# Eight sample rows of an fp32 input projection, multiplied in four column groups of TensorE's array

## The chip, the cores and the metric

The kernel runs on one core of one Trainium2 chip. The metric is the device time of one execution in microseconds. The kernel before takes 5373.67 us, the median of three runs (5371.43 to 5373.96).

## The reference

One step of a decoder layer for 1024 prompt tokens and 8 sample tokens. This document is about its first large product, `z = h @ w_in`:

```python
h = rms_norm(x, norm1_g) * (1 + sc1) + sh1     # (1024 + 8) rows of 1024
z = h @ w_in                                   # 9744 columns, fp32
qa, ka, va, ra, alr, qb, kb, vb, gza, gzb = jnp.split(z, points, axis=-1)
```

The columns of `z` feed two token mixers; their outputs are merged and projected, and an expert retrieval follows. The eight sample tokens also get new key and value caches: the old caches, shifted by one row, and one new row. The whole is computed in fp32.

## The kernel before

The program runs through stages one after another: `modulation`, `norm_and_project`, the prompt's mixers, the sample's mixers, merge and route, and the experts. Every stage waits for the one ahead of it. The change touches the second half of `norm_and_project` alone.

The normalised rows lie transposed in SBUF as `hT`, 128 partitions by 8 chunks of the 1024 inputs by 1032 rows. `w_in` is worked through in 21 steps of 464 columns (W). Three buffers `win` (U = 3) take turns; seven rounds of three steps make the loop, and the first round is written out ahead of it. A step has nine row tiles: eight of 128 prompt rows and a ninth with the eight sample rows (t == TILES).

TensorE, for each step: it waits until the step's weights are loaded (`w_l`), then goes through the nine tiles. For a tile it waits until an older tile has been copied out of the PSUM bank (`evac`; three banks `pz`), and adds up eight products, one for each chunk. The stationary operand is a slice of `hT`, 128 columns of the array for a prompt tile and eight for the sample tile; the 464 weight columns stream past (line 389). At the end of the step it waits for its own last product and raises `used` (line 394).

ScalarE copies each tile from PSUM to a staging buffer `z_stage` (line 371). After the ninth tile it issues two stores to `z_scratch` in HBM: the eight prompt tiles (line 374, 1024 rows of 1856 bytes) and the sample rows (line 375, eight rows). It issues them from its own DMA queue, and while an issue lasts it copies nothing. Before a step it waits until the store that used the same staging buffer three steps earlier has landed (`zout`).

SP loads the weights of the next round (line 357), each when `used` says that a buffer is free. After every third load it issues one sample's shifted copy of the three caches (line 353): 508, 2044 and 8188 KB from HBM to HBM, in 16 pieces each. After the last load three such sets are left, so nine copies are issued in a row.

VectorE does nothing in this half of the stage.

Of the kernel before, what the change touches and what calls it, by code (L numbers as in the profile page):

```python
# [14 lines left out]
P = 128  # L15
D = 1024
KD = D // P
SEQ = 1024
TILES = SEQ // P
NS = 8  # L20
ROWS = SEQ + NS
# [29 lines left out]
def at_least(eng, sem, value):  # L51

    if not isinstance(value, int) or value > 0:
        eng.wait_ge(sem, value)
# [9 lines left out]
def first_then_loop(eng, n, body):  # L64

    body(0)
    with eng.Fori(1, n) as i:
        body(i)
# [176 lines left out]
def norm_and_project(k, misc):  # L245

    nc = k.nc
    W, U = WIN, WIN_BUFS
    STEPS = INW // W
    assert STEPS * W == INW and STEPS % U == 0  # L250
    x_in, sqs, steps, h_made, hps, hev = (k.sem("n1_" + n) for n in ("loaded", "squares", "steps", "h_made", "hT_psum", "hT_ready"))
    gm_s, root = k.sem("n1_gain_steps"), k.sem("n1_root")
    w_l = k.win_loaded
    prod, evac, used, zout = k.sem("z_product"), k.sem("z_evacuated"), k.sem("win_used"), [k.sem(f"z_stored{u}") for u in range(U)]
    with k.phase() as f:
        hT = f.sb("hT", [P, KD, ROWS])
        w = k.win
        wv = k.i["w_in"][0].rearrange("(k p) n -> p k n", p=P)
        with k.phase() as f1:
            xs = k.x_rows  # L260
            mods = f1.sb("n1_mod", [P, 2, 2, D])
            g = f1.sb("n1_g", [P, D])
# [3 lines left out]
            with nc.Block() as block:  # L266
                @block.sync
                def _(sp):
                    sp.dma_start(mods[:, 0, :, :].rearrange("p a d -> p (a d)"), k.mod[0:1, 0:2 * D].to_broadcast([P, 2 * D])).then_inc(x_in, 16)
                    sp.dma_start(mods[0:NS, 1, :, :].rearrange("p a d -> p (a d)"), k.mod[1:1 + NS, 0:2 * D]).then_inc(x_in, 16)  # L270
                    sp.dma_start(g[:, :], k.i["norm1_g"].to_broadcast([P, D])).then_inc(x_in, 16)

                def rows_of(i):
                    return NS if isinstance(i, int) and i == TILES else P

                def all_tiles(eng, body):

                    body(0, 0)
                    body(1, 1)
                    with eng.Fori(1, TILES // 2) as j:  # L280
                        for b in range(2):
                            body(2 * j + b, b)
                    body(TILES, 0)

                @block.scalar
                def _(act):
                    act.wait_ge(k.x_loaded, 32)
                    act.wait_ge(gm_s, 1)
                    for i in range(TILES + 1):
                        R = rows_of(i)  # L290
                        at_least(act, sqs, i - 1)
                        nc.scalar.activation(junk[0:R, i % 2, :], xs[0:R, i, :], ACT.Square, accum_out=ss[0:R, i:i + 1]).then_inc(sqs, 1)
                    act.wait_ge(steps, 2)
                    nc.scalar.activation(rs[:, :], ss[:, :], ACT.Sqrt).then_inc(root, 1)

                    def tile(i, b):
                        R = rows_of(i)
                        act.wait_ge(hps, i + 1)
                        nc.scalar.copy(hT[:, :, bass.ds(i * P, R)], pT[b][:, :, 0:R]).then_inc(hev, 1)
                    all_tiles(act, tile)  # L300

                @block.vector
                def _(dve):
                    nc.vector.memset(ss[:, :], 1.0).then_inc(gm_s, 1)
                    dve.wait_ge(x_in, 48)
                    dve.wait_ge(k.x_loaded, 32)
                    for n, R in ((0, P), (1, NS)):
                        nc.vector.scalar_tensor_tensor(out=mods[0:R, n, 1, :], in0=mods[0:R, n, 1, :], scalar=1.0, in1=g[0:R, :],
                                                       op0=ALU.add, op1=ALU.mult).then_inc(gm_s, 1)
# [30 lines left out]
        zst = [f.sb(f"z_stage{u}", [P, TILES + 1, W]) for u in range(U)]  # L340
        NBK = 3
        pz = [f.ps(f"z_ps{b}", [P, 512]) for b in range(NBK)]
        T1 = TILES + 1
        zp = k.z[0:SEQ, :].rearrange("(t p) n -> p t n", p=P)
        with nc.Block() as block:
            @block.sync
            def _(sp):
                def shift_caches(n):

                    for name, (width, _) in zip(("w128", "w512", "w2048"), GROUPS):  # L350
                        src = k.i["cache_kv_" + name][0, bass.ds(n, 1), 1:width].rearrange("n w a h d -> n (w a h d)")
                        dst = k.o["kv_" + name + "_sample"][0, bass.ds(n, 1), 0:width - 1].rearrange("n w a h d -> n (w a h d)")
                        sp.dma_start(dst.rearrange("n (p f) -> n p f", p=16), src.rearrange("n (p f) -> n p f", p=16)).then_inc(k.cachecopy, 16)
                with sp.Fori(1, STEPS // U) as j:
                    for u in range(U):
                        sp.wait_ge(used, j * U + u + 1 - U)
                        sp.dma_start(w[u][:, :, :], wv[:, :, bass.ds(j * (U * W) + u * W, W)]).then_inc(w_l[u], 16)
                    shift_caches(j)
                shift_caches(0)
                for n in range(STEPS // U, NS):  # L360
                    shift_caches(n)

            @block.scalar
            def _(act):
                def step(j):
                    for u in range(U):
                        at_least(act, zout[u], 32 * j)
                        for t in range(T1):
                            R = NS if t == TILES else P
                            act.wait_ge(prod, j * (U * T1) + u * T1 + t + 1)  # L370
                            nc.scalar.copy(zst[u][0:R, t, :], pz[t % NBK][0:R, 0:W]).then_inc(evac, 1)  # L371
                        act.wait_ge(evac, j * (U * T1) + (u + 1) * T1)
                        cols = bass.ds(j * (U * W) + u * W, W)
                        act.dma_start(zp[:, :, cols], zst[u][:, 0:TILES, :]).then_inc(zout[u], 16)
                        act.dma_start(k.z[SEQ:ROWS, cols], zst[u][0:NS, TILES, :]).then_inc(zout[u], 16)
                first_then_loop(act, STEPS // U, step)
                for u in range(U):
                    act.wait_ge(zout[u], 32 * (STEPS // U))

            @block.tensor  # L380
            def _(pe):
                def step(j):
                    for u in range(U):
                        pe.wait_ge(w_l[u], 16 * j + 16)
                        for t in range(T1):
                            R = NS if t == TILES else P
                            at_least(pe, evac, j * (U * T1) + u * T1 + t + 1 - NBK)
                            for c in range(KD):
                                last = nc.tensor.matmul(pz[t % NBK][0:R, 0:W], hT[:, c, t * P:t * P + R], w[u][:, c, :],  # L389
                                                        start=(c == 0), stop=(c == KD - 1))  # L390
                            last.then_inc(prod, 1)

                        nc.tensor.wait_ge(prod, j * (U * T1) + (u + 1) * T1)
                        pe.sem_inc(used, 1)
                first_then_loop(pe, STEPS // U, step)


# [1370 lines left out]
```

## Time and profile before

| | us |
|---|---|
| median of three runs | 5373.67 |
| span of the profiled execution | 5373.3 |
| TensorE busy in it | 4294.4 |
| input projection: first record to the end of the last | 152.95 to 1355.83 |

The profile is one execution, read by views: the page, busy time by stretch, groups of instructions by line and shape, a timeline of one engine, and the DMA queues in a stretch. PE is TensorE's products, PEld its weight loads, DVE VectorE, ACT ScalarE, SP the engine that issues most transfers; ACTq and SPq are the issues of DMAs. Each fp32 product of the code appears as two weight loads and two products. Products are pipelined: a record begins before the one ahead of it ends, so the distance between starts tells the pace. Queue q10 of the DMA view carries ScalarE's transfers, q1 those of SP.

### The profile page before, as it was taken

Reading aid. Unit: us, or ns where it says so; the run is one execution under the profiler, and the core shown is the slowest. Engines: PE = TensorE matmul, PEld = TensorE weight load, DVE = VectorE, ACT = ScalarE, POOL = GpSimd, SP = SyncE. Lnnn points to the kernel's source line nnn. Section 1 sums busy time; section 2 is a strip of 40 time slices with the busy share of each in tenths; the row PEclk is TensorE's granted clock in tenths of the full one; section 3 lists DMA queues with packets and bytes.
Section 4 is the critical chain, followed back from the end, with each engine's and each line's share of the span. In section 5 each row is a group of like instructions: output and inputs, shape, how many; then the busy total and the mean of one; then the engine's idle time right before and its main releaser. Section 6 shows DMA issues by size and latency. Waiting matters only on the chain. (4 is left out here: it accounts for less than half of the span.)

```text
span 5373.3 us, 34069 instructions
## 1 busy us (share of the span) xinstructions
PE 4294.4 (80%) x10904; PEld 1933.8 (36%) x10904; DVE 2306.1 (43%) x6223; ACT 854.3 (16%) x2151; POOL 1087.3 (20%) x1039
## 2 busy tenths in 40 slices
PE   6999999999657677888667777777777777877777
PEld 1444444444335433444223333333333333333332
DVE  1100000000344453887855555555555555555555
ACT  1100000000343201121101111111111111111111
POOL 0000000000000000000034444444434444334442
PEclk8999999999788778999879999999998999989999
DMA  8044244436534533111079999999999999999997
GB/s 279 30 166 139 73 151 139 167 117 214 166 127 147 181 118 124 49 59 42 10 309 421 421 421 421 421 421 421 421 420 415 421 418 418 416 421 416 413 421 308
DMA packets 283406, 1432.47 MB, mean 267 GB/s; under 512 B 25571, under 2 KB 97547, under 8 KB 147412
## 3 DMA queue, kind: packets, MB, share of 16 engines
q0 software_dynamic: 148896, 1082.36, 48.6%
q1 hardware_dynamic: 109862, 299.80, 16.3%
q10 hardware_dynamic: 24512, 48.68, 2.3%
q8 instruction: 63, 1.03, 0.1%
q14 instruction: 73, 0.60, 0.0%
HBM read 1352.64 MB, written 169.67 MB: 283 GB/s over the span
## 5 line engine op out<-in xcount | busy, mean ns | idle before, releaser
L1609 PE MATMUL ex_acc<-ex_UV,ex_diag 128*128 128x512 f32 x4096 | 1992.9, 644 | 604.8 <-ACT ex_diag L1636 604.7
L1693 DVE CUSTOM_DVE_ANT_0 ex_UV<-ex_UV,ex_h 128x1024 f32<-128x1024 f32 x1024 | 1193.8, 1222 | 1017.9 <-DMA ex_UV<-in_peer_uv,expert_idx 1017.9
L1609 PEld LDWEIGHTS ex_acc<-ex_UV,ex_diag 128*128 128x128 f32 x4096 | 822.6, 206 | 1775.2 <-issue 1774.6
L1576 POOL DMA_INDIRECT ex_UV<-in_peer_uv,expert_idx x1024 | 1077.2, 1052 | 1525.2 <-PE ex_acc L1609 1255.4
L389 PE MATMUL z_ps<-win,hT 128*128 128x464 f32 x3024 | 1186.7, 554 | 16.8 <-ACT z_stage L371 11.7
L389 PEld LDWEIGHTS z_ps<-win,hT 128*128 128x128 f32 x3024 | 538.3, 179 | 664.4 <-issue 647.8
L736 DVE TENSOR_TENSOR mx_x<-mx_G,mx_ab 128x512 f32<-128x512 f32 x8 | 5.5, 686 | 1225.7 <-PE mx_G L591 1225.7
L1632 ACT ACTIVATE ex_u<-ex_u 128x4 f32<-128x4 f32 x256 | 52.6, 206 | 2050.1 <-DVE ex_u L1488 2050.1
L1636 ACT ACTIVATE ex_diag<-misc,ex_w 128x128 f32<-128x128 f32 x1024 | 326.8, 389 | 118.1 <-DVE ex_w L1701 117.2
L1569 POOL DMA_INDIRECT ex_UV<-in_peer_uv,ex_idxT x8 | 7.6, 952 | 1347.9 <-DVE ex_idxT L1647 1345.7
L371 ACT COPY z_stage<-z_ps 128x464 f32<-128x464 f32 x189 | 102.8, 545 | 1101.0 <-PE z_ps L389 1075.1
L504 POOL DMA_DIRECT2D mx_masks<-table_masks x1 | 0.7, 711 | 1364.4 <-POOLq L138 1364.4
L1198 PE MATMUL rt_G<-rt_wO,rt_Tg 128*128 128x512 f32 (+1 forms) x288 | 146.3, 672 | 9.2 <-ACT rt_Tg L1255 9.2
L1198 PE MATMUL rt_G<-rt_wQ,rt_Tg 128*128 128x512 f32 (+1 forms) x288 | 127.2, 600 | 9.1 <-ACT rt_Tg L1255 9.1
L1198 PE MATMUL rt_G<-rt_wA,rt_Tm 128*128 128x512 f32 (+1 forms) x288 | 126.8, 599 | 2.3 <-DMA rt_wA<-in_w_branch_a 2.3
L601 PE MATMUL mx_T<-misc,mx_z 128*128 128x128 f32 x96 | 19.7, 340 | 116.9 <-ACT mx_o L711 116.9
L1198 PEld LDWEIGHTS rt_G<-rt_wO,rt_Tg 128*128 128x128 f32 (+1 forms) x288 | 58.1, 205 | 92.3 <-issue 80.7
L240 PE MATMUL mod_ps<-ada,cT 128*9 128x512 f32 x192 | 85.3, 608 | 0.4 <-DVE cT L218 0.4
L1693 DVE DVE_READ_ACCUMULATOR2_ANT ex_a<- 128x1 f32 x1024 | 85.1, 83 | 0.0
L1198 PE MATMUL rt_G<-rt_wB,rt_Tm 128*128 128x512 f32 (+1 forms) x144 | 69.1, 636 | 16.1 <-ACT rt_s L1303 16.1
L1198 PEld LDWEIGHTS rt_G<-rt_wQ,rt_Tg 128*128 128x128 f32 (+1 forms) x288 | 50.9, 179 | 79.8 <-issue 68.7
L1198 PEld LDWEIGHTS rt_G<-rt_wA,rt_Tm 128*128 128x128 f32 (+1 forms) x288 | 51.9, 181 | 75.5 <-issue 72.8
(317 smaller groups left out, 2643.0 us busy)
## 6 DMA issues: line engine op xcount, KB each, us to landing
out_kv_w_sample<-in_cache_kv_w SPq DMA_DIRECT2D x8, 8188.0 KB, 41.1
win<-in_w_in SPq DMA_DIRECT2D x21, 1856.0 KB, 10.0
z_scratch<-z_stage ACTq DMA_DIRECT2D x21, 1856.0 KB
ada<-in_ada_w SPq DMA_DIRECT2D x12, 2048.0 KB, 8.0
mx_z<-z_scratch SPq DMA_DIRECT2D x72, 256.0 KB, 3.6
ex_UV<-in_peer_uv,expert_idx POOLq DMA_INDIRECT x1024, 13.8
out_kv_w_sample<-in_cache_kv_w SPq DMA_DIRECT2D x8, 2044.0 KB, 16.7
mx_zg<-z_scratch SPq DMA_DIRECT2D x8, 1544.0 KB, 7.0
```

Source lines behind the costliest of these rows:

```text
L240: last = nc.tensor.matmul(pm[u][:, :], cT[:, c, :], w[u][:, c, :], start=(c == 0), stop=(c == KD - 1))
L371: nc.scalar.copy(zst[u][0:R, t, :], pz[t % NBK][0:R, 0:W]).then_inc(evac, 1)
L389: last = nc.tensor.matmul(pz[t % NBK][0:R, 0:W], hT[:, c, t * P:t * P + R], w[u][:, c, :], start=(c == 0), stop=(c == KD - 1))
L601: last = nc.tensor.transpose(T0[:, hc(h)], zt[b][:, 0, hc(h)], ident)
L736: nc.vector.tensor_tensor(heads(x[:, :]), heads(G[0][:, :]), ab[:, :].unsqueeze(2).to_broadcast([P, GH, P]), ALU.add).then_inc(s["x"], 1)
L1198: last = nc.tensor.matmul(G[0:R, bank + b, :], T[:, off + c, 0:R], w[:, c, b * 512:(b + 1) * 512], start=(c == 0), stop=(c == n - 1))
L1569: pool.indirect_dma_start(out=UV[HALF + n][:, :], out_offset=None, in_=uv_dram, in_offset=bass.IndirectOffsetOnAxis(ap=idxT[:, n:n + 1], a ...
L1576: pool.indirect_dma_start(out=UV[n % RING][:, :], out_offset=None, in_=uv_dram, in_offset=bass.IndirectOffsetOnAxis(ap=k.idx[:, n:n + 1], ...
L1609: last = nc.tensor.matmul(acc[i % 2][:, b, :], dg[:, n % RING, :], V[n % RING][:, b * 512:(b + 1) * 512], start=(j == 0), stop=(j == PER_T ...
L1632: nc.scalar.activation(uu[:, quad(q)], uu[:, quad(q)], ACT.Tanh, scale=GELU_C).then_inc(p["g_tanh"], 1)
L1636: nc.scalar.activation(dg[:, n % RING, :], ident, ACT.Copy, scale=w[:, n % RING:n % RING + 1]).then_inc(p["diag"], 1)
L1693: nc.vector.tensor_tensor_reduce(out=U[r], in0=U[r], in1=h2[i % 2][:, :], scale=1.0, scalar=0.0, op0=ALU.mult, op1=ALU.add, accum_out=a[:, ...
```

## The change

The sample tile is taken out of the loop over nine tiles. The step's 464 columns are cut into four quarters of 116. For each chunk, four products are issued with the same eight rows of `hT` as stationary operand, each with a quarter of the weight columns, and each writes to eight partitions of its own, from 0, 32, 64 and 96, in a PSUM tile `pq`. So each uses other 32 columns of the array. ScalarE copies all 128 partitions of `pq` by 116 columns at once, and issues four stores for the sample rows, one for each quarter, eight rows of 464 bytes each. The counts of `zout` grow from 32 to 80 a step. VectorE clears the three `pq` tiles once ahead of the steps; TensorE and ScalarE wait for that.

```diff
+        QW = W // 4
+        pq = [f.ps(f"z_sample_ps{u}", [P, QW]) for u in range(U)]
...
-                        at_least(act, zout[u], 32 * j)
-                        for t in range(T1):
-                            R = NS if t == TILES else P
+                        at_least(act, zout[u], 80 * j)
+                        for t in range(TILES):
                             act.wait_ge(prod, j * (U * T1) + u * T1 + t + 1)
-                            nc.scalar.copy(zst[u][0:R, t, :], pz[t % NBK][0:R, 0:W]).then_inc(evac, 1)
+                            nc.scalar.copy(zst[u][:, t, :], pz[t % NBK][:, 0:W]).then_inc(evac, 1)
+                        act.wait_ge(prod, j * (U * T1) + (u + 1) * T1)
+                        nc.scalar.copy(zst[u][:, TILES, 0:QW], pq[u][:, :]).then_inc(evac, 1)
                         act.wait_ge(evac, j * (U * T1) + (u + 1) * T1)
                         cols = bass.ds(j * (U * W) + u * W, W)
                         act.dma_start(zp[:, :, cols], zst[u][:, 0:TILES, :]).then_inc(zout[u], 16)
-                        act.dma_start(k.z[SEQ:ROWS, cols], zst[u][0:NS, TILES, :]).then_inc(zout[u], 16)
+                        for g in range(4):
+                            quarter = bass.ds(j * (U * W) + u * W + g * QW, QW)
+                            act.dma_start(k.z[SEQ:ROWS, quarter], zst[u][32 * g:32 * g + NS, TILES, 0:QW]).then_inc(zout[u], 16)
...
+            @block.vector
+            def _(dve):
+                for u in range(U):
+                    last = nc.vector.memset(pq[u][:, :], 0.0)
+                last.then_inc(pq_clear, 1)
...
-                        for t in range(T1):
-                            R = NS if t == TILES else P
+                        for t in range(TILES):
                             at_least(pe, evac, j * (U * T1) + u * T1 + t + 1 - NBK)
                             for c in range(KD):
-                                last = nc.tensor.matmul(pz[t % NBK][0:R, 0:W], hT[:, c, t * P:t * P + R], w[u][:, c, :],
+                                last = nc.tensor.matmul(pz[t % NBK][:, 0:W], hT[:, c, t * P:(t + 1) * P], w[u][:, c, :],
                                                         start=(c == 0), stop=(c == KD - 1))
                             last.then_inc(prod, 1)
+                        at_least(pe, evac, j * (U * T1) + u * T1 + T1 - NBK)
+                        for c in range(KD):
+                            for g in range(4):
+                                last = nc.tensor.matmul(pq[u][32 * g:32 * g + NS, :], hT[:, c, SEQ:ROWS], w[u][:, c, g * QW:(g + 1) * QW],
+                                                        start=(c == 0), stop=(c == KD - 1))
+                        last.then_inc(prod, 1)
...
+                pe.wait_ge(pq_clear, 1)
                 first_then_loop(pe, STEPS // U, step)
```

## Rows read from the trace of the kernel before

**Rows 1.** The page: span, and busy time of each engine.
```profile
span 5373.3 us, 34069 instructions
PE 4294.4 (80%) x10904; PEld 1933.8 (36%) x10904; DVE 2306.1 (43%) x6223; ACT 854.3 (16%) x2151; POOL 1087.3 (20%) x1039
```

**Rows 2.** Busy time by stretch: PE, PEld, DVE, ACT, POOL; clock, DMA share, GB/s.
```profile
1005.00:1176.00 171.00, 169.32 (x433) 76.92 (x434) 0.00 (x0) 14.85 (x28) 0.00 (x0) 1.00 0.38 131
```

**Rows 3.** TensorE's timeline in the projection: start, length in us, records.
```profile
209.63 56.38 PE L389 MATMUL z_ps<-win,hT 128*128 128x464 f32 x144 [0.30 <-PE z_ps L389]
266.31 56.38 PE L389 MATMUL z_ps<-win,hT 128*128 128x464 f32 x144 [0.30 <-PE z_ps L389]
...
1232.56 18.94 PE L389 MATMUL z_ps<-win,hT 128*128 128x464 f32 x48 [0.28 <-PE z_ps L389]
1259.35 39.80 PE L389 MATMUL z_ps<-win,hT 128*128 128x464 f32 x96 [7.85 <-ACT z_stage L371]
1299.43 56.40 PE L389 MATMUL z_ps<-win,hT 128*128 128x464 f32 x144 [0.28 <-PE z_ps L389]
```

**Rows 4.** SP's timeline: the next stage's first transfer.
```profile
1364.39 0.40 SPq L525 DMA_DIRECT2D mx_alr<-z_scratch  x1
```

**Rows 5.** Groups by line and shape: records, busy us, mean ns of one, idle before.
```profile
L389 PE MATMUL z_ps<-win,hT 128*128 128x464 f32 x2688 | 1053.9, 554 | 16.8 <-ACT z_stage L371 11.7 <-PE z_ps L389 4.6 <-PEq L266 0.6
L389 PE MATMUL z_ps<-win,hT 128*8 128x464 f32 x336 | 134.3, 552 | 0.0
```

**Rows 6.** Timeline of weight loads in the sample tile of one step.
```profile
657.46 0.09 PEld L389 LDWEIGHTS z_ps<-win,hT 128*8 128x8 f32 x1 [0.30 <-issue]
657.85 0.09 PEld L389 LDWEIGHTS z_ps<-win,hT 128*8 128x8 f32 x1 [0.30 <-issue]
```

**Rows 7.** Busy time by stretch, line 927 alone (sample stage): PE, PEld, clock.
```profile
1970.00:1975.00 5.00, 5.00 (x49) 4.12 (x47) 1.00 0.00 0
```

**Rows 8.** Instructions of line 927: duration in ns, shortest, median and longest.
```profile
L927 PEld LDWEIGHTS sm_upd_ps<-sm_kv,sm_pm x192: 89/90/133, 1959.9 to 1982.3; 128*8 128x8 f32 x192
L927 PE MATMUL sm_upd_ps<-sm_kv,sm_pm x192: 272/273/417, 1959.9 to 1982.4; 128*8 128x128 f32 x192
```

**Rows 9.** TensorE's timeline: eight transposes of eight rows, ahead of the projection.
```profile
151.73 0.66 PE L336 MATMUL hT_ps<-misc,n_h 8*128 8x8 f32 x8 [0.62 <-DVE n_h L325]
```

**Rows 10.** The same transposes with two larger ones: duration in ns, shortest, median, longest.
```profile
L336 PE MATMUL hT_ps<-misc,n_h x10: 200/202/364, 150.6 to 152.2; 8*128 8x8 f32 x8, 128*128 128x128 f32 x2
```

**Rows 11.** ScalarE's timeline around the start of the twentieth step.
```profile
1176.39 0.37 ACTq L375 DMA_DIRECT2D z_scratch<-z_stage  x1
...
1233.00 0.38 ACTq L374 DMA_DIRECT2D z_scratch<-z_stage  x1
1233.55 25.09 ACTq L375 DMA_DIRECT2D z_scratch<-z_stage  x1
```

**Rows 12.** ScalarE's timeline: the first copy of a step without that stall.
```profile
1011.88 0.55 ACT L371 COPY z_stage<-z_ps 128x464 f32<-128x464 f32 x1 [6.75 <-PE z_ps L389]
```

**Rows 13.** SP's timeline: the last nine cache copies.
```profile
1176.02 6.17 SPq L353 DMA_DIRECT2D out_kv_w_sample<-in_cache_kv_w  x9
```

**Rows 14.** Busy time by stretch, columns as in rows 2, while these copies run.
```profile
1176.00:1284.00 108.00, 99.87 (x250) 46.52 (x251) 0.00 (x0) 7.99 (x15) 0.00 (x0) 0.97 1.00 342
```

**Rows 15.** DMA queues, 1005 to 1062 us: packets, MB, share; an issue's time to landing.
```profile
q10 hardware_dynamic: 1056, 1.92, 8.7%
...
out_kv_w_sample<-in_cache_kv_w SPq DMA_DIRECT2D x1, 8188.0 KB, 41.0
```

**Rows 16.** DMA queues, 1175.5 to 1184.5 us: ScalarE's.
```profile
q10 hardware_dynamic: 419, 0.78, 22.1%
```

**Rows 17.** DMA queues, 1184.5 to 1258.64 us: ScalarE's.
```profile
q10 hardware_dynamic: 547, 1.02, 3.6%
```

**Rows 18.** TensorE's timeline in the prompt's mixers: products of changing shape.
```profile
1410.31 0.64 PE L670 MATMUL mx_G<-mx_zg,mx_attm 64*64 64x256 f32 x2
1410.88 0.65 PE L671 MATMUL mx_G<-mx_S,mx_qE 128*64 128x256 f32 x2
```

## What the change will do: the prediction

> **What bounds the kernel now.** I read the page first: one core, a span of 5373.3 us, TensorE busy 80% of it [rows 1]. That share is an average over stages; the change lies in one stage only, the input projection, so the next view is busy time by stretch inside it. In a stretch of 171 us (1005 to 1176) TensorE is busy for 169.32, at full granted clock, with the DMA engines at 0.38 and ScalarE at 15 us [rows 2]. This stage is bound by TensorE alone. TensorE's own timeline shows the shape: 21 steps of 144 records, a start every 56.68 us [rows 3]. Only the twentieth is longer: it starts at 1232.56, stops after three tiles, waits 7.85 us for ScalarE and lasts to 1299.43, 66.87 us. What releases the stage's end is the last step; the next stage's first transfers are issued at 1364.39, 8.6 us after TensorE's last record [rows 4]. So what a step loses, the whole kernel loses, unless another wait takes it. There is such a wait, in the twentieth step, and it is half of this prediction.
>
> **The sample tile, removed.** The groups by shape give 2688 records of 128*128 and 336 of 128*8, both 128x464 and both about 0.55 us long [rows 5]: eight sample rows cost as much per record as 128 prompt rows. 336 records over 21 steps are 16 a step (8 row chunks, two records for each fp32 product). Records overlap, so spacing counts, not length: the weight loads of the sample tile come every 0.39 us [rows 6], 16 x 0.39 = 6.24 us a step, 131 us over 21 steps. This is on the path throughout.
>
> **The sample tile, added.** Each chunk now has four products of 116 columns, again two records each: 64 records a step with a quarter of the columns. First the length of one. The nearest row is the sample stage's product with eight weight columns and 128 moving columns: 49 records touch a stretch of 5.00 us and one lasts 0.27, so (5.00 + 0.27) / 49 = 0.108 us apart [rows 7, 8]. From 464 columns at 0.39 to 128 at 0.108 is 0.84 ns a column; 116 columns give 0.098 us. One after another, 64 x 0.098 = 6.27 us: nothing gained. The whole gain depends on how many column groups run at once, and no row of this trace shows two groups at once. The bounds: no overlap, 6.27 us; four at a time, 16 x 0.098 = 1.57 us.
>
> I take two at a time. The code issues group by group, and the two records of one product have the same group, so the second has to wait for the first. If records start in order, the next group's first record can start only with this one's second: per chunk four slots instead of eight, 32 slots a step. A slot lies between 0.098 us and the time to issue two small pairs of load and product. Eight tiny transposes take 0.66 us [rows 9], of which the last record is 0.20 [rows 10], so (0.66 - 0.20) / 7 = 0.066 us a pair, 0.132 a slot. That is 3.14 to 4.22 us a step. I take 0.110 a slot, 3.52 us, near the lower end, because the 0.108 row has the same eight columns and nearly the same width. The gain is 6.24 - 3.52 = **2.72 us a step** (2.02 to 3.10).
>
> One rule speaks against it. In the row of 0.108 us each record has a new eight-column load, recorded at 0.09 us [rows 8], and the spacing leaves no room for it: loads hide behind a product in the same array rows. The Trainium skill (TensorE: Matmul & The Clock Gate, Part 3, The mechanism) says that a load overlaps products in flight only where the row group differs; column groups all share the same rows, so by that rule each load would be exposed. The trace does not bear that out for these loads, so it stays a small rival.
>
> **The fixed pieces of a step.** The full tiles are unchanged. The wait for the step's last product and the signal to the loader stay, about 0.3 us before each step [rows 3]. ScalarE copies 116 columns instead of 464 but issues four small stores instead of one: three more at 0.55 us start to start, 1.65 us [rows 11]. It waits 6.75 us for the first tile of the next step [rows 12], which hides this; without that cover it would cost 1.65 us a step. The memset on VectorE before the first step is three fills of 116 columns, and TensorE waits for them once. ScalarE passes 464 columns in 0.55 us [rows 12], so three quarters of that are 0.4 us; I take 0.5 with the signal (0 to 0.8).
>
> **The store queue, the hidden cost.** At 1176 us SP issues nine cache copies in a row [rows 13], as the nineteenth step begins. From 1176 to 1284 the DMA engines are at 1.00 [rows 14]. At that step's end, ScalarE's issue of its second store, the eight sample rows, takes 25.09 us instead of 0.37 [rows 11], and the next tiles are not evacuated: this is TensorE's 7.85 us. I read it as a queue that is full. One step's two stores are 1056 packets on ScalarE's queue [rows 15]: 1032 rows and 24 more, which I take as one closing packet per engine used, 16 and 8. Of the store that was issued with the copies, 419 packets start by 1184.5 and 547 more until 1258.64 [rows 16, 17], when the stuck issue ends: 7.4 a us, or one in 2.17 us on each of 16 engines, while big copy packets pass. At the release 90 packets of it are left and the next store's 1040 are ahead of the stuck issue: some 1130 pending. After the change a step's stores are 1024 + 16 + 4 x (8 + 8) = 1104, and ScalarE gets on only when its fourth quarter is taken. For the same level, 1104 + 1040 + 48 - 1130 = 1062 packets must be through instead of 966: 96 more. Spread over all engines that is 96 / 7.4 = 13 us; if the quarters always use the same eight engines, 12 each x 2.17 = 26 us. It can't be much more, since the copies end near 1284 and the queue then empties: 1284 - 1258.64 = 25 us. Below, it is 0 if four short issues are taken as easily as in undisturbed steps. I take **20 us** (0 to 26). In the other steps a single set of copies lands within 41 us [rows 15], before the next store, so nothing is stuck there.
>
> The release is counted from the start of the copies, which follows the end of the eighteenth step. So eighteen steps' gains count, the nineteenth's is given back as waiting, and the last two count: 20 gains, not 21.
>
> **The sum.** -20 x 2.72 = -54.4; +20 for the store queue; +0.5 for the fill: -33.9 us. The profiled span is 5373.3, the median of the runs 5373.67, 0.4 above it: 5339.8, so **5340 us**. Its own range: the least gain with the worst queue, -40.4 + 26 + 0.8, 5360; the greatest with no queue cost, -62, 5312.
>
> **Rivals.**
> *Four at a time.* If the two records of a product do not hold up the next groups, a step's tile takes 1.57 us, the gain is 4.67 and the sum -93.4 + 20.5 = -73: 5301, or 5281 without the queue's cost. For it: nothing in the rows forbids it; against it: the order of issue. The Trainium skill (TensorEngine Tiling (Array Packing), Key Properties) says that tiles operate independently and may load and multiply in parallel, which speaks for this; no run here shows it yet.
> *Half an overlap.* If every hand-over between groups costs as much as the change of shape in the mixers, where a group of two 256-column records takes 0.57 us [rows 18] instead of 2 x 256 x 0.84 ns = 0.43, so 0.14 us, but only once per chunk, 8 x 0.14 = 1.1 us come off the gain: 1.6, -32 + 20.5 = -12: 5362. With more of them the time is up to 5380.
> *One after another (slower).* The groups do not overlap: 6.27 us for 6.24, no gain, and the queue still has its extra packets: +0.6 + 20.5 = 5395 (5375 without the queue). The place is the twentieth step's wait, and the point from which it decides is a gain of 20.5 / 20 = 1.0 us a step: below that the kernel is slower. For it: no row shows an overlap.
> *Loads exposed.* Slots of 0.098 + 0.09 = 0.19 us, 32 of them 6.0 us: gain 0.2, 5390. Against it stands the 0.108 us row.
> *A drain at each group.* 0.14 us at each of 32 group changes on top of the serial time: 6.27 + 4.5 = 10.8 us, 4.5 us lost a step, 5484. Against: the shape of the array does not change between the groups, as it does in [rows 18].
>
> **How the numbers follow.** Two at a time 0.55, four at a time 0.12, half an overlap 0.12, one after another 0.13, loads exposed 0.05, drains 0.03. The range leaves out most of the last three and the far end of four at a time, about 2 in 10: 5300 to 5385. A measurement here can tell about 0.2%, 10.7 us, from no change. Faster than that: two at a time, four at a time and half of the third, with a little lost where the queue is at its worst, 0.72. Within it: the rest of the third and the serial case without queue cost, 0.09. Slower: 0.19.
>
> **What would show it.** Right: steps of 53.9 to 54.1 us in TensorE's timeline; 64 short records per step whose starts are 0.05 us apart on average; an issue of ScalarE that hangs in the twentieth step, longer in sum than 25 us, and a wait of TensorE there of some 30 us. Steps of 52 us mean four at a time; of 56.7 or more, no overlap. A wait in the twentieth step that stays near 8 to 11 us means that the queue's packets were counted wrongly. A step that shows a new wait, on an evacuation or on the weights, would make the sum wrong at its base.

## The result, and the profile after

The changed kernel takes 5284.9 us, the median of 4 runs (5283.02 to 5289.21), against 5373.82 for the kernel before (4 runs, 5371.43 to 5375.36): a ratio of 0.9838, with a 95% interval of 0.9826 to 0.985. The forecast was 5340 with a range from 5300; the kernel is 55 us faster than that and lies outside the range. The profiled span is 5281.3 us, 92.0 less than before. Where no ratio stands with the time of an experiment below, it is of a single execution.

TensorE's timeline in the projection of the changed kernel answers to [rows 3]: start, length in us, records; in brackets the idle time ahead and what ended it.

```profile
153.44 51.77 PE L401 MATMUL z_ps<-win,hT 128*128 128x464 f32 x128 [1.08 <-DVE z_sample_ps L390]
205.15 1.77 PE L407 MATMUL z_sample_ps<-win,hT 128*8 128x116 f32 x64
207.26 50.05 PE L401 MATMUL z_ps<-win,hT 128*128 128x464 f32 x128 [0.33 <-ACT z_stage L375]
...
570.47 1.77 PE L407 MATMUL z_sample_ps<-win,hT 128*8 128x116 f32 x64
572.55 50.08 PE L401 MATMUL z_ps<-win,hT 128*128 128x464 f32 x128 [0.31 <-ACT z_stage L375]
622.56 1.77 PE L407 MATMUL z_sample_ps<-win,hT 128*8 128x116 f32 x64
...
1147.45 18.94 PE L401 MATMUL z_ps<-win,hT 128*128 128x464 f32 x48 [0.31 <-ACT z_stage L375]
1177.49 33.47 PE L401 MATMUL z_ps<-win,hT 128*128 128x464 f32 x80 [11.09 <-ACT z_stage L373]
1210.89 1.77 PE L407 MATMUL z_sample_ps<-win,hT 128*8 128x116 f32 x64
1212.98 50.08 PE L401 MATMUL z_ps<-win,hT 128*128 128x464 f32 x128 [0.31 <-ACT z_stage L375]
1262.98 1.77 PE L407 MATMUL z_sample_ps<-win,hT 128*8 128x116 f32 x64
```

A step is now 52.09 us (622.56 less 570.47) where it was 56.68: 4.59 us less, not 2.72. (The first step of each round of three comes 0.47 us later in both kernels: 57.15 us after the one ahead of it before, 52.56 now. The difference is the same 4.59.) The sample tile is the line of 64 records, 1.77 us long. (Where the brackets name ScalarE's copy with some 0.3 us, TensorE waits for its own last product, as before.) The twentieth step still stops after three tiles, and it waits 11.09 us instead of 7.85. The stage ends at 1264.75 instead of 1355.83, 91.08 us earlier; nearly the whole difference of the spans lies here. (The medians differ by 88.9.)

The groups by shape answer to [rows 5]: records, busy us, mean ns, idle ahead.

```profile
L401 PE MATMUL z_ps<-win,hT 128*128 128x464 f32 x2688 | 1055.6, 555 | 21.0 <-ACT z_stage L373 11.1 <-ACT z_stage L375 8.9 <-DVE z_sample_ps L390 1.1
L407 PE MATMUL z_sample_ps<-win,hT 128*8 128x116 f32 x1344 | 37.2, 263 | 0.0
L407 PEld LDWEIGHTS z_sample_ps<-win,hT 128*8 128x8 f32 x1344 | 31.6, 90 | 14.2 <-issue 14.2
```

The full tiles are as they were (555 ns against 554). The sample tile's records fell from 134.3 us busy to 37.2, over 21 steps.

How many of its records run at once is seen in busy time by stretch, for the sample line of the changed kernel alone, in three short stretches at a tile's beginning (PE busy and records that touch the stretch, PEld the same, clock).

```profile
622.57:622.65 0.08, 0.08 (x4) 0.08 (x8) 1.00 0.00 0
622.67:622.74 0.07, 0.07 (x8) 0.07 (x5) 1.00 0.00 0
622.77:622.84 0.07, 0.07 (x12) 0.07 (x5) 1.00 0.00 0
```

Four records, then eight, then twelve: every 0.1 us four more begin, and a record lasts 0.26 us. The view does not name a record's group; that four starts at a time need four groups follows from the first experiment below, where one group starts one record in 0.099 us. Eight loads are already there in the first stretch.

ScalarE's timeline around the start of the twentieth step answers to [rows 11].

```profile
1147.20 0.26 ACT L375 COPY z_stage<-z_sample_ps 128x116 f32<-128x116 f32 x1 [1.19 <-PE z_sample_ps L407]
1147.62 0.40 ACTq L378 DMA_DIRECT2D z_scratch<-z_stage  x1
1148.18 28.59 ACTq L381 DMA_DIRECT2D z_scratch<-z_stage  x4
1176.89 1.44 ACT L373 COPY z_stage<-z_ps 128x464 f32<-128x464 f32 x3 [29.43 <-issue]
```

The four quarter stores together hang for 28.59 us, where one issue hung for 25.09. The hang that the prediction feared is there; but counted from the start of the nine copies it ends at 81.3 us (1176.77 less 1095.51), before at 82.6 (1258.64 less 1176.02 [rows 11, 13]). It ends 1.3 us sooner, not 20 us later.

### The profile page after: what moved, and what is told of

Its sections match the earlier page's. It is cut to its first block, busy times and chain, and to the rows that moved or that the text cites. A ratio compares the mean times of both kernels' runs of the same rounds, so it can differ in the third digit from the quotient of the medians.

```text
span 5281.3 us, 36261 instructions
## 1 busy us (share of the span) xinstructions
PE 4200.4 (80%) x11912; PEld 1935.2 (37%) x11912; DVE 2305.0 (44%) x6226; ACT 848.5 (16%) x2151; POOL 1089.1 (21%) x1039
## 4 chain that ended last, share of the span: by engine, by line
DMA 26%; PE 11%; DVE 7%; POOL 4%; issue 2%; ACT 1%; POOLq 0%; ACTq 0%; DVEq 0%; PEldq 0%
DMA ex_UV<-in_peer_uv,expert_idx 26%; PE ex_acc L1628 10%; DVE ex_UV L1712 6%; POOL ex_UV L1595 4%; ACT ex_diag L1655 0%; PE ex_acc L1614 0%; ACT ex_u L1651 0%; DVE ex_w L1720 0%; DVE ex_t L1506 0%; DVE ex_t L1505 0%; DVE ex_u L1507 0%; DVE ex_t L1718 0%; PE ex_bc L1607 0%; DMA ex_UV<-in_peer_uv,ex_idxT 0%; PE ex_acc L1607 0%
## 5 line engine op out<-in xcount | busy, mean ns | idle before, releaser
L1712 DVE CUSTOM_DVE_ANT_0 ex_UV<-ex_UV,ex_h 128x1024 f32<-128x1024 f32 x1024 | 1193.8, 1222 | 1020.1 <-DMA ex_UV<-in_peer_uv,expert_idx 1020.1
L401 PE MATMUL z_ps<-win,hT 128*128 128x464 f32 x2688 | 1055.6, 555 | 21.0 <-ACT z_stage L373 11.1
L401 PEld LDWEIGHTS z_ps<-win,hT 128*128 128x128 f32 x2688 | 510.9, 191 | 555.5 <-issue 535.8
L373 ACT COPY z_stage<-z_ps 128x464 f32<-128x464 f32 x168 | 91.6, 546 | 990.6 <-PE z_ps L401 961.2
L1217 PEld LDWEIGHTS rt_G<-rt_wO,rt_Tg 128*128 128x128 f32 (+1 forms) x288 | 57.4, 203 | 91.6 <-issue 80.3
L1217 PEld LDWEIGHTS rt_G<-rt_wQ,rt_Tg 128*128 128x128 f32 (+1 forms) x288 | 51.1, 180 | 81.3 <-issue 70.2
```

The costliest lines, as they stand in the source:

```text
L373: nc.scalar.copy(zst[u][:, t, :], pz[t % NBK][:, 0:W]).then_inc(evac, 1)
L401: last = nc.tensor.matmul(pz[t % NBK][:, 0:W], hT[:, c, t * P:(t + 1) * P], w[u][:, c, :], start=(c == 0), stop=(c == KD - 1))
L1217: last = nc.tensor.matmul(G[0:R, bank + b, :], T[:, off + c, 0:R], w[:, c, b * 512:(b + 1) * 512], start=(c == 0), stop=(c == n - 1))
L1712: nc.vector.tensor_tensor_reduce(out=U[r], in0=U[r], in1=h2[i % 2][:, :], scale=1.0, scalar=0.0, op0=ALU.mult, op1=ALU.add, accum_out=a[:, ...
```

## Experiments: how many column groups run at once

**All quarters in one group.** The four products of a chunk stay, of 116 columns each, but all write to partitions 0 to 7, in four PSUM banks; ScalarE makes four small copies, and one store remains. The lines of the product, against the changed kernel:

```diff
-                                last = nc.tensor.matmul(pq[u][32 * g:32 * g + NS, :], hT[:, c, SEQ:ROWS], w[u][:, c, g * QW:(g + 1) * QW],
+                                last = nc.tensor.matmul(pq[g][0:NS, 0:QW], hT[:, c, SEQ:ROWS], w[u][:, c, g * QW:(g + 1) * QW],
```

> The same four narrow products a chunk, but all four write from partition 0, so all use the same 32 columns of the array (each in a PSUM bank of its own; four small copies, one store). If the gain comes from four column groups at once: 64 records of 0.098 us one after another, 6.2 to 6.3 us for the sample tile, steps of 56.7 us, total 5374 to 5380. If the gain came from narrower products alone: 1.8 us as in the changed kernel, steps of 52.1, total 5285.

It took 5379.03 us (before in the same group of runs: 5375.3). Its timeline of TensorE, one step:

```profile
1058.59 6.51 PE L399 MATMUL z_sample_ps<-win,hT 128*8 128x116 f32 x64
1065.38 50.08 PE L393 MATMUL z_ps<-win,hT 128*128 128x464 f32 x128 [0.28 <-PE z_sample_ps L399]
1115.39 6.51 PE L399 MATMUL z_sample_ps<-win,hT 128*8 128x116 f32 x64
```

The same 64 records take 6.51 us, (6.51 - 0.26) / 63 = 0.099 us apart. So narrower products give nothing by themselves, and a slot, the time from one start to the next in a group, is 0.099 us, as the prediction scaled it from the row of 0.108 us. The gain is the overlap of column groups.

**Four records to a group in a row.** The chunks are taken in pairs, so that a group gets two products, four records, before the next group's turn.

```diff
-                        for c in range(KD):
+                        for c2 in range(0, KD, 2):
                             for g in range(4):
-                                last = nc.tensor.matmul(...)
+                                for c in (c2, c2 + 1):
+                                    last = nc.tensor.matmul(...)
```

> The changed kernel, but each column group gets two chunks (four records) before the next group's turn. Theory A, each column group holds one product in progress and one waiting, and issue stops at a third: two groups at a time, 32 slots of 0.099 us, 3.2 us, steps of 53.7, total about 5315. Theory B, issue runs many records ahead of the array: four at a time as before, 1.6 to 1.8 us, steps of 52.1, total 5285. My prediction's assumption, starts strictly in order: 52 slots, 5.1 us, steps of 55.6.

**Sixteen in a row.** The loop over groups goes outside the loop over chunks.

```diff
-                        for c in range(KD):
-                            for g in range(4):
+                        for g in range(4):
+                            for c in range(KD):
```

> The changed kernel, but all eight chunks (16 records) of a column group before the next group. Theory A: a group's run takes 16 slots and the next group can begin two slots before it ends, 58 slots, 5.7 us, steps of 56.2, total about 5362 to 5366. Theory B with some 16 to 32 records ahead: two groups at a time, 3.2 us, total 5315. Strictly in order: 61 slots, 6.0 us.

**Eight in a row**, as with the pairs, but four chunks at a time.

> The changed kernel, but four chunks (eight records) of a column group before the next group's turn. The run with pairs of chunks kept four groups at work, the one with all chunks of a group in a row overlapped only the last four records of each run: theory F, a column group takes four records, one in progress and three waiting, and issue stops at a fifth. Then a run of eight holds issue for four slots, and the tile ends after 36 slots of 0.099 us, 3.6 us, steps of 54.0, total about 5323. With room for three it would be 4.3 us and 5337, for five 2.9 us and 5309, for two (theory A) 5.0 us and 5350.

The sample tiles, in the timelines of the three kernels in this order (pairs, sixteen, eight):

```profile
1093.67 1.79 PE L408 MATMUL z_sample_ps<-win,hT 128*8 128x116 f32 x64
```
```profile
1098.03 5.35 PE L407 MATMUL z_sample_ps<-win,hT 128*8 128x116 f32 x64
```
```profile
1072.93 3.81 PE L408 MATMUL z_sample_ps<-win,hT 128*8 128x116 f32 x64
```

The times are 5285.79, 5354.61 and 5326.68 us. Neither of the two theories holds for both of the first runs: theory A gave 3.2 us for the pairs, where 1.79 was measured, and theory B 3.2 us for sixteen in a row, where 5.35 was measured. If records started strictly in the order of issue, longer runs would cost at once: with four records in a row, the next group could begin only beside the fourth. The pairs cost nothing (1.79 against 1.77). What fits all five tiles is a group that takes four records, one at work and three that wait, while the issue goes on to the next group and stops only at a fifth. A run of n records then begins n - 4 slots after the run ahead of it, or with it where n is 4 or less:

| records in a row | slots by this count | (slots - 1) x 0.099 + 0.26 | measured, us |
|---|---|---|---|
| 2 (the change) | 16 | 1.75 | 1.77 |
| 4 | 16 | 1.75 | 1.79 |
| 8 | 7 x 4 + 8 = 36 | 3.73 | 3.81 |
| 16 | 3 x 12 + 16 = 52 | 5.31 | 5.35 |
| one group for all | 64 | 6.50 | 6.51 |

The run of eight was made after this count had been drawn from the others, and it tells four from its neighbours: three records a group gave 4.3 us, five 2.9. The count is a fit to these five orders of products of one width; no view shows the waiting records themselves. Two at a time, the prediction's choice, gives 32 slots for the change, 3.33 us where 1.77 was measured; it falls.

## Experiments: the store queue

**Only the four stores.** The kernel before, with its one store of the sample rows cut into four quarters; nothing else of the change.

```diff
-                        act.dma_start(k.z[SEQ:ROWS, cols], zst[u][0:NS, TILES, :]).then_inc(zout[u], 16)
+                        for g in range(4):
+                            quarter = bass.ds(j * (U * W) + u * W + g * (W // 4), W // 4)
+                            act.dma_start(k.z[SEQ:ROWS, quarter], zst[u][0:NS, TILES, g * (W // 4):(g + 1) * (W // 4)]).then_inc(zout[u], 16)
```

> The kernel before with one part of the change alone: the sample rows are stored by four transfers of 116 columns instead of one of 464; the products are as before. Theory L, the four stores do cost queue room, and in the changed kernel this was paid by its store being issued 0.28 us earlier against the cache copies: here the store is not earlier, so ScalarE's issues in the nineteenth step's end hang for 45 to 50 us instead of 25, TensorE waits 28 to 34 us in the twentieth step, total 5394 to 5400. Rival N, the four stores cost nothing: issues of 25 to 28 us in sum, total 5374 to 5377.

It took 5403.24 us, 28 more than before. ScalarE's timeline in its twentieth step:

```profile
1235.39 54.81 ACTq L377 DMA_DIRECT2D z_scratch<-z_stage  x4
```

and TensorE's, the first line being its first step:

```profile
152.99 58.15 PE L391 MATMUL z_ps<-win,hT 128*128 128x464 f32 x144 [0.56 <-PEq L266]
...
1290.91 40.54 PE L391 MATMUL z_ps<-win,hT 128*128 128x464 f32 x96 [37.59 <-ACT z_stage L371]
```

So the cost that the prediction put at 20 us (0 to 26) is real: taken alone it is 28, and TensorE's wait grows by 29.7. (Theory L holds, but hang, wait and time all came out above its ranges, the time by 3 us.) Something else in the change pays for it.

**The changed kernel, with its stores issued a little later.** One more copy of 116 columns on ScalarE, into a buffer that nobody reads, ahead of the sample rows' copy.

```diff
+                        nc.scalar.copy(late[:, :], pq[u][:, :])
                         nc.scalar.copy(zst[u][:, TILES, 0:QW], pq[u][:, :]).then_inc(evac, 1)
```

> The changed kernel with one more copy of 116 columns by ScalarE (to a buffer that nothing reads) ahead of the copy of the sample rows, so that the step's stores are issued some 0.3 us later, as late against the cache copies as before the change. Theory L, the four stores' price was paid by the earlier issue: the issues at the end of the nineteenth step hang for about 55 us instead of 28.6, TensorE waits 36 to 41 us in the twentieth step instead of 11.1, total 5308 to 5316. Rival N, the order of 0.3 us does not matter: 28 to 30 us, total 5285.

It took 5319.99 us, 35 more than the changed kernel, for a copy of about 0.26 us that TensorE doesn't wait for; that is 4 us above the range of theory L, whose wait of 36 to 41 us came. Its twentieth step, on ScalarE's timeline and on TensorE's:

```profile
1148.96 58.40 ACTq L383 DMA_DIRECT2D z_scratch<-z_stage  x4
```
```profile
1208.08 34.08 PE L403 MATMUL z_ps<-win,hT 128*128 128x464 f32 x80 [41.06 <-ACT z_stage L374]
```

The DMA view counts ScalarE's packets (q10), with their MB and their share of the engines' time. Here they are from the first of the nine copies on, first for 10 us, then to the end of the hang, for the kernel before:

```profile
q10 hardware_dynamic: 472, 0.88, 22.4%
...
q10 hardware_dynamic: 965, 1.79, 5.6%
```

for the changed kernel (its nine copies begin at 1095.51):

```profile
q10 hardware_dynamic: 743, 1.38, 35.3%
...
q10 hardware_dynamic: 1223, 2.14, 6.8%
```

and for the changed kernel with the later stores, in the first 10 us and in 81.3 us:

```profile
q10 hardware_dynamic: 543, 1.01, 25.8%
...
q10 hardware_dynamic: 1030, 1.90, 6.1%
```

With a step's quarter stores, 1223 packets are through when ScalarE gets on (1222 to 1227 in the runs of four, eight and sixteen in a row too), 258 more than the 965 of before, where the prediction counted 96. A step's packets are the 1104 that the prediction counted, as the DMA view shows for an undisturbed stretch of the changed kernel, 990 to 1042 us:

```profile
q10 hardware_dynamic: 1104, 1.92, 9.5%
```

What it had wrong is the level at which ScalarE gets on. In its own count some 1130 packets were pending then before the change; now it is 1104 + 1040 + 48 - 1223 = 969. So the number of pending packets alone does not set the release, and what does is not shown.

Against these 258 stand 271 more that pass in the first 10 us (743 against 472). In these 10 us the copies move little yet: SP's queue carries 2.22 MB, and 24.4 MB from 1104 us to the end of the hang. The kernel with the later stores lacks 200 of these; at 81.3 us it stands at 1030, 193 short, and it is held until the copies end. What goes with the packets of the first 10 us, from run to run, is the lead, the time from the issue of the large store to that of the first of the nine copies:

| kernel | lead, us | packets in 10 us | hang, us | TensorE waits, us |
|---|---|---|---|---|
| before | 0.17 | 472 | 25.09 | 7.85 |
| before, four stores | 0.17 | 474 | 54.81 | 37.59 |
| change, later stores | 0.30 | 543 | 58.40 | 41.06 |
| change | 0.45 | 743 | 28.59 | 11.09 |
| pairs | 0.46 | 746 | 29.59 | 12.08 |

The runs of eight and of sixteen in a row, both with a lead of 0.46 us, agree with the pairs (749 and 748 packets, waits of 11.18 and 9.57 us). The lead grew because ScalarE copies the sample rows in 0.26 us instead of 0.535, while the copies still follow TensorE's last product of the step.

**A large lead, on both kernels.** The store of the eight prompt tiles is issued as soon as the eighth is copied, ahead of the sample rows. For the changed kernel:

```diff
+                        act.wait_ge(evac, j * (U * T1) + u * T1 + TILES)
+                        cols = bass.ds(j * (U * W) + u * W, W)
+                        act.dma_start(zp[:, :, cols], zst[u][:, 0:TILES, :]).then_inc(zout[u], 16)
                         act.wait_ge(prod, j * (U * T1) + (u + 1) * T1)
                         nc.scalar.copy(zst[u][:, TILES, 0:QW], pq[u][:, :]).then_inc(evac, 1)
                         act.wait_ge(evac, j * (U * T1) + (u + 1) * T1)
-                        cols = bass.ds(j * (U * W) + u * W, W)
-                        act.dma_start(zp[:, :, cols], zst[u][:, 0:TILES, :]).then_inc(zout[u], 16)
```

> Kernel before, with the store of the eight prompt tiles issued as soon as the eighth tile is copied, ahead of the sample tile's copy: some 6 us earlier in each step, so 6 us ahead of the last nine cache copies instead of 0.17. Nothing is removed and no packet is saved. If what decides is how many packets of that store pass before the copies fill the DMA engines, nearly all of its 1040 pass first, ScalarE's issue in the twentieth step is not held, TensorE does not wait, and the time falls by about the 10 us that the kernel with early cache copies lost: 5362 to 5366. If only the number of packets of a step counts, the issue hangs as before: 5373 to 5376, with a wait of 7 to 8 us.

> The changed kernel with the same reordering: the prompt tiles' store is issued about 1.6 us earlier, some 2 us ahead of the copies instead of 0.45. If the lead decides, the hang of 28.59 us in the twentieth step shrinks and the wait of 11.09 us goes with it: 5271 to 5278. If the packet count decides, nothing changes: 5283 to 5288.

The kernel before, so ordered, takes 5358.12 us (ratio 0.9968, 0.9956 to 0.9979), the changed one 5269.94 (0.9805, 0.9789 to 0.9822, against the kernel before). In the first, the lead is 6.5 us. Its DMA view shows ScalarE's packets in these 6.5 us and in the first 10 us of the copies:

```profile
q10 hardware_dynamic: 1040, 1.90, 77.1%
...
q10 hardware_dynamic: 16, 0.01, 0.4%
```

and its timelines of ScalarE and of TensorE the twentieth step:

```profile
1228.57 0.38 ACTq L373 DMA_DIRECT2D z_scratch<-z_stage  x1
1234.88 0.30 ACTq L377 DMA_DIRECT2D z_scratch<-z_stage  x1
```
```profile
1234.44 56.40 PE L391 MATMUL z_ps<-win,hT 128*128 128x464 f32 x144 [0.28 <-PE z_ps L391]
```

All 1040 packets of the large store are through before the copies begin, no issue hangs, and no step waits. In the changed kernel the lead is 1.90 us, and 907 packets pass in the first 10 us. The hang in its twentieth step does not go; it shrinks from 28.59 us to 18.96:

```profile
1147.22 18.96 ACTq L382 DMA_DIRECT2D z_scratch<-z_stage  x4
```

TensorE has three tiles' room, the 18.94 us of its three banks, so its wait shrinks from 11.09 us to 0.90. With the same stores and the same packets, an earlier issue takes the wait away on both kernels: the lead decides. The times came out 4 and 1 us below the ranges given for them. For the kernel before, the end of the stage explains as much, which the expectation left out: the last large store is earlier too, and the next stage's first transfer is issued 3.4 us after TensorE's last record, where it was 8.6 [rows 4].

## Experiments: without the jam, and a faster version

**The last copies ahead of the first step.** Two of the three cache copy sets that were left at the end are issued before the loop of loads, in both kernels, so that only one set follows the last load, as after every other round.

```diff
+                shift_caches(0)
+                for n in range(STEPS // U, NS):
+                    shift_caches(n)
                 with sp.Fori(1, STEPS // U) as j:
...
                     shift_caches(j)
-                shift_caches(0)
-                for n in range(STEPS // U, NS):
-                    shift_caches(n)
```

> The kernel before, but two of the three last sets of cache copies are issued ahead of the first step, where the DMA engines are at 0.13, so that one set is left at the end as in the other steps. If the full store queue alone makes the twentieth step long, its 10.2 us over 56.7 go and nothing takes their place: no issue of ScalarE over 1 us, total 5362 to 5365. If the copies only move the stall to the first steps: 5370 to 5376.

> The changed kernel with the same move of two sets of copies. The twentieth step has 11.1 us of wait and 2.4 us at the lower clock: total 5270 to 5273. The difference to the kernel before with the same move is then the change by itself, 21 steps of 4.59 us less 0.5 for the fill: 95 to 97 us, against 89 to 92 between the two kernels as they stand. If the stall moves to the first steps: 5280 to 5285.

The kernel before, so changed, takes 5364.49 us (ratio 0.998, 0.9971 to 0.999), the changed one 5272.87 (0.981, 0.9793 to 0.9826). Neither waits in the twentieth step. The last lines of the projection in their timelines of TensorE, the kernel before first:

```profile
1290.29 56.40 PE L389 MATMUL z_ps<-win,hT 128*128 128x464 f32 x144 [0.28 <-PE z_ps L389]
...
1249.24 1.77 PE L407 MATMUL z_sample_ps<-win,hT 128*8 128x116 f32 x64
```

The stages end at 1346.69 and 1251.01, 95.68 apart. In this stage, that is the change by itself: 21 x 4.59 = 96.4, less 0.7 by which the changed kernel starts its first step later (153.18 against 152.46), the fill among it. Of the whole kernel the expectation said 95 to 97 too, and there it missed: the spans of the two traces differ by 93.5 us, the medians by 91.6. Part of this is that the next stage's first transfer follows the last record after 9.3 us instead of 8.6; the rest lies in what follows, and no run here shows where.

**And no stop at the end of a step.** SP takes the count of finished tiles as its signal that a weight buffer is free, and TensorE no longer waits for its own last product.

```diff
-                        sp.wait_ge(used, j * U + u + 1 - U)
+                        sp.wait_ge(prod, j * (U * T1) + (u + 1) * T1 - U * T1)
...
-                        nc.tensor.wait_ge(prod, j * (U * T1) + (u + 1) * T1)
-                        pe.sem_inc(used, 1)
```

> The changed kernel with two sets of cache copies ahead of the first step, and SP waiting on the count of finished tiles itself before it loads new weights, so that TensorE no longer waits for its own last product at the end of a step. In the changed kernel this wait shows as 8.9 us before the first tiles of 20 steps. If it is on the path and nothing takes its place: 9 to 10 us under the run with early copies, 5262 to 5264. If the first tile then waits for ScalarE's copy of an older tile instead, or for its weights: 5268 to 5273.

It takes 5261.19 us (5258.94 to 5264.44), a ratio of 0.9793 (0.9777 to 0.9809), the lowest time of all these kernels, 0.8 us below the range that was given for it. In its timeline the records follow without a gap, and a step is 51.71 us (669.52 less 617.81):

```profile
617.81 1.77 PE L407 MATMUL z_sample_ps<-win,hT 128*8 128x116 f32 x64
619.51 50.08 PE L401 MATMUL z_ps<-win,hT 128*128 128x464 f32 x128
669.52 1.77 PE L407 MATMUL z_sample_ps<-win,hT 128*8 128x116 f32 x64
```

Its combination with the earlier store was not tried.

## Why the prediction was wrong

**The bound** was right: TensorE alone, and what a step loses the kernel loses, but for the twentieth step.

**The sample tile removed, and the slot** were right: 6.24 us, and 0.098 us against the 0.099 measured with one group. (The sum took 0.110 for a slot with two groups at work, a little long.)

**Two at a time is the step that failed.** The prediction put it so: if records start in order, the next group's first record can start only with this one's second. The runs show all four groups at work at once: 16 slots a step instead of 32, and a gain of 4.59 us instead of 2.72. What fits them is that a group keeps up to four records and lets the issue pass on. The far rival, four at a time, had 4.67. The premise was a rule of order that no row had shown, and it carried the whole gain. The Trainium skill (TensorE: Matmul & The Clock Gate, Part 3, The mechanism) says that products keep program order in start and in end. By that rule the two records of a product would hold the next group up; 64 records in 16 slots, and the free pairs, don't agree with it here. The Trainium skill (TensorEngine Tiling (Array Packing), Key Properties) says that tiles operate independently, and the rival rested on this. The 16 slots agree with it, up to four records to a group in a row; the 3.81 us for eight show a limit.

**Loads exposed** was rightly kept small: 64 loads of 90 ns are 5.8 us, and the tile is 1.77 us long. The Trainium skill's rule (TensorE: Matmul & The Clock Gate, Part 3, The mechanism) that a load overlaps only where the row group differs does not hold for these column groups.

**The store queue is the second term that failed.** The mechanism was right, and alone it costs 28 us, a little more than the upper end of 26. But +20 became -1.3. The packets to be passed were 258 more, not 96, as the level of pending packets at which ScalarE gets on did not stay. The prediction's own sign of a wrong count, a wait that stays near 8 to 11 us, came with 11.09; yet the count was too low, which alone makes the wait longer. And the working counted what the four stores add, and kept the time at which they are issued as it was. ScalarE's copy of 0.26 us instead of 0.535 was in the prediction's hands, and its effect on who comes first at the DMA engines was not asked for.

**The fixed pieces** were right. The extra issues are hidden in undisturbed steps. The fill delays TensorE's first record by 0.49 us (153.44 against 152.95), as forecast.

**A term that nothing foresaw** is the granted clock of the first step. It takes 53.82 us (207.26 less 153.44) instead of 52.09. Busy time by stretch at its start, in the changed kernel (PE, PEld, DVE, ACT, POOL; the clock is the third number from the end):

```profile
153.44:156.00 2.56, 2.56 (x5) 1.26 (x6) 0.00 (x0) 0.00 (x0) 0.00 (x0) 0.67 0.00 0
156.00:160.00 4.00, 4.00 (x10) 1.94 (x9) 0.00 (x0) 0.00 (x0) 0.00 (x0) 0.79 0.00 0
160.00:165.00 5.00, 5.00 (x15) 2.41 (x14) 0.00 (x0) 0.55 (x1) 0.00 (x0) 1.00 0.00 0
```

and in the kernel before:

```profile
152.95:156.00 3.05, 3.05 (x8) 1.60 (x9) 0.00 (x0) 0.00 (x0) 0.00 (x0) 1.00 0.00 0
```

A part of the first two stretches is run at the lower level, 1.2 GHz, where the kernel before had 2.4 GHz throughout; that is 1.73 us. It would be easy to blame the longer pause ahead of it, 1.08 us instead of 0.56. But the kernel before with four stores paused 0.56 us and its first step took 58.15 us too, where the kernel before took 56.38. So the pause is not needed for it, and what sets the clock there stays open. Nor is it shown to be a cost of the change: of the thirteen traces here, only that of the kernel before ran its first step at 2.4 GHz throughout, and the kernel before with earlier copies (57.93 us) or an earlier store (58.20 us) did not. Whether these 1.7 us would come again with the same two kernels, no run shows.

**The count of 20 gains** was right. The nineteenth step's 4.59 us come back as waiting, less the 1.3 by which the release is earlier: 3.24 (11.09 - 7.85).

**The sum again.** 21 x 4.59 = 96.4, less 3.2 of waiting, less 0.5 for the fill, less 1.7 for the clock of the first step: 91.0 us, where the stage's end moved by 91.08. Against the forecast's 33.9: the overlap 20 x 1.87 = 37.4, the queue 21.3, the clock -1.7. Both errors go the same way, and the range had room for one of them only: four groups at once was given 0.12, with 5301 at the range's edge, and the case without the queue's cost as well, 5281, was named but left outside.

## What to carry to other kernels

Before a gain is halved by a rule of order, ask which row shows the rule; where none does, the case without it deserves a chance near the other's. When a small transfer is split or an engine's piece gets shorter, ask not only how many packets are added, but which queue now comes first at the moment when a large transfer starts: here 0.15 us of lead, between 0.30 and 0.45, was worth 30 us of waiting. Products with few stationary columns can share the array by column groups, in fp32 too; here the whole gain came only while no more than four records went to one group in a row.

## What the runs showed that was not expected

A column group seems to hold four records of 116 columns, and the fifth in a row to stop the issue for all groups (1.79 us for runs of four, 3.81 for eight, 5.35 for sixteen).

A lead of 0.17 us lets 472 packets through in 10 us, 0.45 us lets 743. Why a lead of 0.13 or 0.28 us more is worth 71 or 271 packets stays open: the large store alone passes 1040 packets in 6.5 us, which is some 160 a us. Nor does it go in proportion: the kernel with one group, with a lead of 0.03 us, lets 477 packets through.

Kernels with the same work and the same pause ahead of the projection's first step began it at a different clock: 56.38 us for that step in one, 57.93 to 58.20 in three others. In all twelve traces but that of the kernel before, a part of the first step ran at 1.2 GHz.
